# Three GpSimd tensor products moved to VectorE, and a layer norm ended by two fused instructions

**Profiler page.** The page is one execution under the profiler, slowest core; times in us unless marked ns, Lnnn a source line. Parts: engine busy times, 40 slices in busy tenths (PEclk is TensorE's granted clock), DMA queues, the critical chain, the costliest instruction groups (busy, mean ns, idle before and its releaser), DMA issues.

```text
span 432.3 us, 5231 instructions; the slowest of 8 cores (427.7 to 432.3 us)
## 1 busy us (share of the span) xinstructions
PE 411.9 (95%) x1962; PEld 341.9 (79%) x1962; DVE 310.3 (72%) x334; ACT 242.2 (56%) x268; POOL 16.8 (4%) x27
## 2 busy tenths in 40 slices
PE   7699999999999999996999999999999999999893
PEld 6587888888878888884888888889878788888682
DVE  2793855556869937789588545464889999889892
ACT  3976311535567826683364135355778697778640
POOL 2000110000020001004000000001000000000000
PEclk9999999999999999999799999999999999999898
DMA  7773151455756437674365153577999999999911
GB/s 194 219 223 144 50 146 49 136 193 174 234 187 223 167 99 211 227 242 146 99 205 186 49 194 147 194 213 256 301 349 336 343 298 336 348 344 315 331 73 49
DMA packets 25000, 88.97 MB, mean 206 GB/s; under 512 B 2960, under 2 KB 3216, under 8 KB 24976
## 3 DMA queue, kind: packets, MB, share of 16 engines
q1 hardware_dynamic: 23904, 85.47, 60.5%
q0 software_dynamic: 928, 3.15, 2.7%
q10 hardware_dynamic: 144, 0.02, 0.0%
HBM read 88.10 MB, written 0.53 MB: 205 GB/s over the span
## 4 chain that ended last, share of the span: by engine, by line
PE 86%; DVE 6%; DMA 3%; ACT 2%; issue 2%; SPq 1%; ACTq 0%
PE proj L1377 14%; PE proj L1379 13%; PE proj L1381 13%; PE proj L1326 5%; PE proj L1328 5%; PE proj L1330 5%; PE proj L1255 3%; PE proj L1256 3%; PE proj L1257 3%; PE ps_b L1419 3%; DMA raw<-x_t 3%; PE ps_b L1255 2%; PE ps_a L1255 2%; PE ps_b L1256 2%; PE ps_a L1256 2%
## 5 line engine op out<-in xcount | busy, mean ns | idle before, releaser
L769 DVE TENSOR_TENSOR w_lo<-raw,w_hi 128x1024 fp32r<-128x1024 f32 (+1 forms) x78 | 95.0, 1231 | 56.7 <-ACT w_hi L513 56.5
L513 ACT CAST w_hi<-raw 128x1024 fp32r<-128x1024 f32 (+1 forms) x78 | 80.8, 1043 | 93.9 <-PE proj L1381 37.4
L769 DVE TENSOR_TENSOR late_split<-late_raw,late_split 128x1024 fp32r<-128x1024 f32 x33 | 39.8, 1215 | 0.0
L513 ACT CAST late_split<-late_raw 128x1024 fp32r<-128x1024 f32 x33 | 34.4, 1051 | 6.9 <-DMA late_raw<-w_stream 6.5
L1326 PE MATMUL proj<-h_hi,w_hi 128*128 128x512 f32 x112 | 36.0, 403 | 0.6 <-DVE fgt L861 0.6
L1328 PE MATMUL proj<-h_lo,w_hi 128*128 128x512 f32 x112 | 35.0, 394 | 0.0
L1330 PE MATMUL proj<-h_hi,w_lo 128*128 128x512 f32 x112 | 34.5, 390 | 0.0
L1377 PE MATMUL proj<-w_hi,h_hi 128*128 128x512 f32 x96 | 30.6, 400 | 4.0 <-DVE w_lo L769 4.0
L1379 PE MATMUL proj<-w_lo,h_hi 128*128 128x512 f32 x96 | 30.1, 395 | 0.0
L1381 PE MATMUL proj<-w_hi,h_lo 128*128 128x512 f32 x96 | 30.0, 394 | 0.0
L769 DVE TENSOR_TENSOR late_split<-late_raw,w_hi 128x1024 fp32r<-128x1024 f32 x22 | 26.8, 1217 | 4.4 <-ACT w_hi L513 4.3
(11 more groups left out here) (256 smaller groups left out, 825.1 us busy)
## 6 DMA issues: line engine op xcount, KB each, us to landing
raw<-w_stream SPq DMA_DIRECT2D x97, 512.0 KB, 4.7
late_raw<-w_stream SPq DMA_DIRECT2D x55, 512.0 KB, 8.6
raw<-x_t SPq DMA_DIRECT2D x8, 512.0 KB, 5.2
raw<-w_stream SPq DMA_DIRECT2D x2, 384.0 KB, 10.1
spatial<-w_spatial POOLq DMA_DIRECT2D x1, 512.0 KB, 6.1
hgrn_g<-rows POOLq DMA_DIRECT2D x1, 512.0 KB, 6.8
mixed<-rows POOLq DMA_DIRECT2D x1, 512.0 KB, 6.7
ln_b<-rows POOLq DMA_DIRECT2D x1, 512.0 KB, 7.6
```

What stands on the lines that cost most here:

```text
L513: nc.scalar.copy(hi[:, cols], src[:, cols]).then_inc(w_hi_ready, 1)
L769: nc.vector.tensor_tensor(lo[:, rest], src[:, rest], f32(hi[:, rest]), ALU.subtract).then_inc(w_lo_ready, 1)
```

**Old kernel.**

| what | value |
|---|---|
| time, median of 2 runs | 460.43 us (450.98 to 469.88) |
| the profiled execution's own time | 434.05 us |
| its span on the slowest core (7) | 432.3 us |
| spans of the 8 cores | 427.7 to 432.3 us |
| mean granted TensorE clock of the cores | 0.984 to 0.993 |
| busy: TensorE, VectorE, ScalarE, GpSimd | 411.9, 310.3, 242.2, 16.8 us |
| `w_lo` split on VectorE, 128x1024, mean of 78 | 1.231 us |
| VectorE `v_norm` tensor_scalar L908, 128x1024 | 0.81 us, start 192.80 |
| GpSimd product `s_gate` L480 | 2.40 us, start 125.03 |
| the `w_lo` split on VectorE that began at 125.91 | 2.60 us |
| TensorE's wait for VectorE (`fgt` L861) that ended at 129.79 | 0.56 us |
| GpSimd sum `v_norm` + `ln_b` L490 | 2.39 us, start 197.08 |
| `mix` on TensorE (L1431) | 212.1 to 213.8 us |

**Reference program.**

```python
h = rms_norm(x, norm_mix_g)
u, v, q, f, i, g, gate_a, gate_b = split(h @ w_in)

# branch A
v  = layer_norm(gelu(v))            # (v - mean) * rsqrt(var + eps) * ln_g + ln_b
mixed = einsum('gts,bnsgd->bntgd', causal(w_s), v) + b_s
y_a = (gelu(u) * mixed) @ W_A

# branch B: gated recurrence over all earlier tokens, then
o = o * rsqrt(mean(o*o, per head) + eps) * hgrn_norm_g * silu(g)
y_b = o @ W_B

x = x + (sigmoid(gate_a) * y_a + sigmoid(gate_b) * y_b) @ W_out
x = x + SwiGLU(rms_norm(x));  out = rms_norm(x)
```

**Patch.** The three GpSimd products are gone. `s_gate * hgrn_g` is a VectorE product, placed at step ga 1. The layer norm's end was a VectorE tensor_scalar (subtract the mean, multiply by the root) and GpSimd's multiply and add; it becomes two VectorE scalar_tensor_tensor instructions, (v - mean) * ln_g before the root is refined, and (that) * root + ln_b behind it, both at step u 3. GpSimd still starts the loads.

```diff
@@ gpsimd
-            pool.wait_ge(own_read, OWN_UNITS.index("g") + 1)
-            nc.gpsimd.tensor_tensor(s_gate[:], s_gate[:], hgrn_g[:], ALU.mult).then_inc(s_gate_ready, 1)
             pool.wait_ge(o_done, 1)
             pool.dma_start(ln_g[:], rows[ROW_LN_G:ROW_LN_G + 1, :].broadcast_to([P, D])).then_inc(ln_loaded, 16)
             pool.dma_start(ln_b[:], rows[ROW_LN_B:ROW_LN_B + 1, :].broadcast_to([P, D])).then_inc(ln_loaded, 16)
-            pool.wait_ge(ln_loaded, 64)
-            pool.wait_ge(ln_step, 1)
-            nc.gpsimd.tensor_tensor(v_norm[:], v_norm[:], ln_g[:], ALU.mult).then_inc(ln_step, 1)
-            pool.wait_ge(ln_step, 2)
-            nc.gpsimd.tensor_tensor(v_norm[:], v_norm[:], ln_b[:], ALU.add).then_inc(z_ready, 1)
@@ vector
+            def gain_gate():
+                dve.wait_ge(own_read, OWN_UNITS.index("g") + 1)
+                dve.wait_ge(ln_loaded, 32)
+                nc.vector.tensor_tensor(s_gate[:], s_gate[:], hgrn_g[:], ALU.mult).then_inc(s_gate_ready, 1)
             def ln_apply():
+                dve.wait_ge(bn_step, 3)
+                dve.wait_ge(ln_loaded, 64)
+                nc.vector.scalar_tensor_tensor(out=v_norm[:], in0=v_norm[:], scalar=mean_var[:, 0:1], in1=ln_g[:],
+                                               op0=ALU.subtract, op1=ALU.mult).then_inc(ln_step, 1)
                 refine(R_LN, small_r[:, 0:1], small_ve[:, 0:1], small_t[:, 0:1])
-                nc.vector.tensor_scalar(v_norm[:], v_norm[:], mean_var[:, 0:1], small_r[:, 0:1],
-                                        ALU.subtract, ALU.mult).then_inc(ln_step, 1)
+                dve.wait_ge(ln_step, 1)
+                nc.vector.scalar_tensor_tensor(out=v_norm[:], in0=v_norm[:], scalar=small_r[:, 0:1], in1=ln_b[:],
+                                               op0=ALU.mult, op1=ALU.add).then_inc(z_ready, 1)
             def add_spatial_bias():
                 dve.wait_ge(mixed_done, 1)
-                dve.wait_ge(ln_step, 2)
+                dve.wait_ge(ln_step, 1)
@@ vector, in the list of steps
+                elif at == ("ga", 1):
+                    gain_gate()
                 elif at == ("ga", 2):
                     forget(3)
```

**Predicted.** TensorE was taken to bound the kernel. Savings of 2.7 us (wait), 0.6 us (F3 gap) and about 2 us (clock), together 5.3 us, came off 460.4 us, giving 455 us, range 429 to 465 us.

**Effect.** Faster: a run takes 1.0% less time than it did.

| | before | changed |
|---|---|---|
| median of all runs | 434.55 us (10 runs) | 428.77 us (11 runs) |
| lowest | 432.19 us | 427.75 us |
| profiled execution, its own time | 434.05 us | 429.92 us |
| span of the slowest core in it | 432.3 us | 428.2 us |
| busy: VectorE / GpSimd, that core | 310.3 / 16.8 us | 307.1 / 9.9 us |

The ratio is 0.9897, 95% interval 0.9868 to 0.9925: faster by 1.0%, some 4.5 us. The difference of the medians is 5.8 us, but four of the ten runs of before lie at 449 to 470 us, the two known beforehand among them, against one of eleven of the changed kernel (482 us): wherever the cores of so long a run are on record, those with the long spans show a lower granted clock, and the ratio leaves such runs out.

A forecast was written before the change was run, and what follows sets the result against it.

The forecast's parts named there:

- The wait, forecast from 4.0 to 1.3 us: Around the layer norm: TensorE's wait for one low part from VectorE shrinks, as the late split comes 2.7 us earlier.
- 4.3 us of stretching: Ahead of the late split: two small VectorE instructions take 2.42 and 2.96 us instead of 0.34 and 0.74; this goes.
- 1.65 us of VectorE work: At the layer norm's end: two fused instructions of about 1.23 us each replace one of 0.81 us.
- The clock, forecast as 2 us of a possible 2.9: Behind the 4.0 us wait: clock averages 0.72 over 12 us, 2.9 us in slow matmuls, about 2 us chance-weighted gain.
- The gap of 0.56 us at the forget gate F3: TensorE's gap at F3, given as 0.6 us, goes as the split beside the `s_gate` product falls from 2.60 to 1.23.
- The moved product, 1.22 us: The `s_gate` product on VectorE, put at 1.2 us, lands where TensorE shows no wait for VectorE.
- the way to a slower kernel that the prediction named: After ga 1 and u 3: VectorE, fuller by 2.8 us, delays splits, opening low-clock waits: 466 us; chance of slower 0.06.
- The layer norm's own latency: Between layer norm and `mix`: off the path, since `mix` starts 12 us after its input was ready.
- the saving of 5.3 us: Whole kernel: 2.7 us from the wait, 0.6 from the F3 gap, about 2 from the clock; 1.2% of 434 us.

**Why the time fell by about 1%, and where the prediction missed.**

**The main cause.** While GpSimd multiplied and added on the 128x1024 tile of the layer norm (3.23 and 2.39 us), VectorE could not run its own next instructions: two that take 0.34 and 0.74 us took 2.42 and 2.96 us, 4.3 us lost. They stood ahead of a weight split in VectorE's queue, and TensorE, which bounds the kernel, waited 4.0 us for that split and then ran for about 6 us at the lower clock (1.2 instead of 2.4 GHz). With the norm's end on VectorE the wait is 1.35 us and the clock stays up. Moving the norm's end alone gave 0.9898 of the time before (0.9850 to 0.9946), the whole change 0.9897 (0.9868 to 0.9925). Putting two idle GpSimd products, which nobody waits for, into the changed kernel took the time to 1.0027 of before (1.0004 to 1.0051). The first shows where the gain is, the second that it comes from the two engines excluding each other and not from a shorter layer norm.

**The wait, forecast from 4.0 to 1.3 us: right, measured 1.35.** The terms were 4.3 us of stretching that would go and 1.65 us of VectorE work that would come. The fused instructions took 1.28 us each where 1.23 was assumed from a split. With the gain and bias left out of the computation the wait fell to 0.2 us on most cores, so the moved arithmetic is what is left in it.

**The clock, forecast as 2 us of a possible 2.9: under-sized for the slowest core.** All of it came back: on the slowest core, which had a mean of 0.72 from 200 to 212 us as four others had, the ten groups of matmuls between the late split and `mix` took 7.87 us before and 5.14 after, 2.73 us. On the three cores with 0.86 it was 1.6 us. The forecast 2 us lies between the two by luck: it was a chance put on whether the clock would come back at all, and not a reading of the cores. That the wait itself costs the clock, and not GpSimd, was shown with two idle VectorE products behind the work of the forget gate F5: GpSimd idle, one long wait of 3.7 to 3.9 us, clock 0.72 or 0.86 over 12 us on all cores, time 0.9988 of before (0.9960 to 1.0017).

**The gap of 0.56 us at the forget gate F3, forecast as gain: it closed, but brought nothing that can be measured.** With the product of `s_gate` alone moved, the kernel took 0.9998 of before (0.9974 to 1.0022). The moved product, 1.22 us, was said to land where TensorE shows no wait for VectorE; but near 139 us, 8 us behind it, TensorE now waits 0.2 us for a split on most cores and 0.9 us on one. A stretch without waits had less slack than the product is long. This is also all that came of the way to a slower kernel that the prediction named, splits that come late because VectorE is fuller, priced at 466 us without a sum: no clock fell behind these small waits.

**The layer norm's own latency, said to be off the path: right.** `mix` had started more than 12 us after its input was ready. With two idle GpSimd products put into the changed kernel behind the norm, the norm itself was as short as without them, and still the gain was gone.

**The predicted time, 455 us with a range from 429 to 465: wrong.** The measured median is 428.77 us, outside the range. The step that failed is the base: the saving of 5.3 us was taken off 460.4 us, the median of two runs that lay 19 us apart, and not off the profiled execution's 434.05 us. With ten runs the kernel before has 434.55 us; less 5.3 us that is 429.3. The range was meant to reach down to the profiled time, but its lower end, 429, lay above what the prediction's own saving gives from there, 434.05 - 5.3 = 428.75 us. The profile had given a hint: granted clocks of 0.984 to 0.993 and all cores within 4.6 us of each other, at a time 17 and 36 us below the two runs. The saving itself, 5.3 us, is somewhat above the 4.5 us of the ratio and inside the 3.3 to 5.7 us of its interval. The sum left out what happens late in the kernel: on the slowest cores TensorE waits again near 405 us (1.92 us before, 2.85 us after) and the clock falls again, and of the 5.4 us gained at the norm 4.1 us are left between the slowest cores of the two profiles; 0.93 us of the difference is that longer wait.

**How the two engines held each other up.** In the trace of the kernel before, GpSimd's product with `ln_g` ran until 197.00 us, and VectorE's instruction of 0.34 us, begun at 194.66, ended at 197.08. The Trainium skill, "SBUF — State Buffer", section "Who interferes with whom", says that a VectorE instruction in a two-port mode, which `tensor_scalar` can enter, contends with GpSimd for a shared pair of ports, and that the one that issues first holds the pair for its whole instruction while the other fully blocks; the trace agrees. Splits have two inputs and collided too:

```profile
125.03 2.40 POOL L480 TENSOR_TENSOR s_gate<-s_gate,hgrn_g 128x1024 f32<-128x1024 f32 x1 [62.83 <-ACT s_gate L572]
125.91 2.60 DVE L769 TENSOR_TENSOR w_lo<-raw,w_hi 128x1024 fp32r<-128x1024 f32 x1 [2.24 <-ACT w_hi L513]
...
193.53 1.22 DVE L769 TENSOR_TENSOR w_lo<-raw,w_hi 128x1024 fp32r<-128x1024 f32 x1
```

The first split began while the product of `s_gate` ran and ended 1.08 us after it. The second began 0.24 us before the product with `ln_g`, and there it was GpSimd's product that took 3.23 us where the other two took 2.40 and 2.39. The same section of the Trainium skill says that a VectorE instruction with two SBUF inputs contends with a GpSimd instruction that reads SBUF; this agrees as well.

**What stays open.** With the two idle VectorE products right behind the layer norm, TensorE's waiting was 3.7 us or a little more as well, but in pieces of 1.24 and 2.24 us; the clock fell on three cores only, and still the kernel took 0.9981 of before (0.9949 to 1.0013). Its slowest core had kept its clock there and lost time near 408 us, behind a wait of 1.94 us for `act_lo`. What sets the length of this late wait, which marks the slowest core both before and after the change, and why the clock falls behind it on some cores only, was not tried. No run separates the share of the shorter wait from that of the clock: the 2.65 and 2.73 us are readings of traces.

**What to carry to other kernels.**

Work on an idle engine is not free when it shares a way into memory with a busy one: look for short instructions of the busy engine whose duration is several times that of the same line elsewhere, and ask whether the work that TensorE waits for stands behind them in the queue. Such a delay costs TensorE its length less the slack, and where one wait is long, also the clock behind it (here 4.0 us and then 1.6 to 2.8 us); where TensorE waited only 0.56 us, undoing the collision gained nothing that could be measured. Before a saving is taken off a time, settle which time is the kernel's usual one: two runs that lie 4% apart are no base, and here the profiled execution, with a mean clock of 0.984 or more on every core, was within 0.5 us of the median of ten. When the metric is the slowest core, look also at what makes a core the slowest: here a second wait, 200 us later, took back part of the gain.

**What the runs showed of the hardware that was not expected.**

- In the collisions seen here VectorE and GpSimd excluded each other for whole instructions: a 0.34 us instruction took 2.42 us beside a GpSimd product, and with shorter GpSimd products (1.89 us and not 2.39) the loss of two such instructions was 3.3 us and not 4.3. So the loss goes by GpSimd's instruction, not by VectorE's. Moving three GpSimd products, 8.0 us of its work, to VectorE made VectorE's busy time smaller, 310.3 to 307.1 us over the whole kernel.
- A single wait of TensorE of 3.7 to 4.9 us was followed by a fallen clock on all eight cores, in four kernels (before, `s_gate` alone moved, idle GpSimd products, idle VectorE products behind F5); one of about 1.35 us on none. Waits of 1.24 and 2.24 us with 3.0 us of work between them were followed by it on three cores of eight. The stretch from 200 to 212 us averaged 0.72 or 0.86 by core. Near 405 us a wait of 1.92 us was followed by a fallen clock on one core of before, and one of 1.80 us on another core was not.
- A fused `scalar_tensor_tensor` on 128x1024 f32 took 1.28 us, a `tensor_tensor` 1.22 and a `tensor_scalar` 0.81: the two fused instructions that end the norm cost 2.56 us on VectorE where the one before cost 0.81.
